# Moving products into the merging steps, zero products ahead of waits, and earlier gate sums in a hybrid decoder layer

## What was changed

The products of keys with queries (`qk`) and the transposes of keys and values (`kt`), with the three VectorE products that read them (PTg, KtG, VtG), move from the start of the chain into merging steps 0 and 1. Products of a zero tile (`still`, 128x512) into the bank that is taken next stand ahead of several waits of TensorE: per block 8 before the projections, 3 before the first setup, 6 before the merging steps of the second chunk (second half), 4 before each of the two norms of `rn`, 5 before the first b branch; 9 ahead of each of the 16 sample value products; 16 and 6 around the last block's norms. The gate sums (`dve_small_g`) go ahead of convolution channel 0. Parts of `setup` come one round later. The group norm keeps its mean in the space of `rtl` and `vnw` in place of `D1`, which PTg now reads later.

```diff
+    def peek(self):
+
+        b = self.ring
+        while b == self.spare:
+            b = (b + 1) % 8
+        if b in self.held:
+            self.wait_ge(*self.held[b])
+        return b
...
+        def pe_warm(E, n):
+            b = E.peek()
+            for _ in range(n):
+                E.e.matmul(pb(b), lhsT=ones_b[:], rhs=still[:], start=True, stop=True)
...
+        MU = [t[:, :].bitcast(F32) for t in (rtl, vnw)]
...
         def pe_soutput(E, b):
+            pe_warm(E, 9)
             E.wait_ge("s_pm", b // 4); E.wait_ge("s_vcb", (b, 3))
...
         def pe_proj(E, blk):
+            pe_warm(E, 8)
             E.wait_ge("norm_T", ((blk, "in"), NT - 1, "k0"))
...
+                if kind == "qkv" and o == 0:
+                    dve_small_g(E, blk)
                 if kind == "qkv":
                     for j in range(CPT):
                         cc = o // 128 + j
...
-                        if cc == SMALL_AT - 1:
-                            dve_small_g(E, blk)
...
         def pe_setup(E, blk, tau):
             key = (blk, tau)
             yield
+            yield
+            if tau == 0:
+                pe_warm(E, 3)
             E.wait_ge("su_g2", key)
...
             E.wait_ge("qkv", (blk, 23))
-            bk = E.take(("kk", key), 1, "n0", key); bqk = E.take(("qk", key), 1, "ptg", key); bt = E.take(("kt", key), 1, "vtg", key)
+            bk = E.take(("kk", key), 1, "n0", key)
             for hh in range(4):
                 h = g * 4 + hh
                 ks = GK[:, h * TB + c0: h * TB + c0 + 128]
-                E.e.matmul(pb(bk, 128, hh * 128), lhsT=ks, rhs=ks, start=True, stop=True)
-                E.e.matmul(pb(bqk, 128, hh * 128), lhsT=ks, rhs=GQ[:, h * TB + c0: h * TB + c0 + 128], start=True, stop=True)
-                E.e.transpose(pbb(bt, 128, hh * 128), ks, ident_b[:])
-                ins = E.e.transpose(pbb(bt, 128, 512 + hh * 128), GV[:, h * TB + c0: h * TB + c0 + 128], ident_b[:])
+                ins = E.e.matmul(pb(bk, 128, hh * 128), lhsT=ks, rhs=ks, start=True, stop=True)
             ins.then_inc(*K.to("kk_mm", key))
...
                 if l == 0:
+                    if tau == NT - 1 and g:
+                        pe_warm(E, 6)
                     E.wait_ge("lv_a", (key, 3)); E.wait_ge("lv_b", (key, 3)); E.wait_ge("mo", (key, 2))
...
                 ins.then_inc(*K.to("v_mm", (key, l)))
+                if l == 0:
+                    b = E.take(("qk", key), 1, "ptg", key)
...
+                if l == 1:
+                    b = E.take(("kt", key), 1, "vtg", key)
...
         def dve_chain(E, blk, tau, g):
...
             if before:
-                E.wait_ge("mo", (before, 2)); E.wait_ge("rec_mm", before)
+                E.wait_ge("mo", (before, 2))
             E.e.tensor_tensor(out=N0[g][:, :], in0=pb(K.bank(("kk", key))), in1=GBm[:, sl], op=ALU.mult).then_inc(*K.to("n0", key))
-            E.e.tensor_tensor(out=PTg[:, sl], in0=pb(K.bank(("qk", key))), in1=D1[:, sl], op=ALU.mult).then_inc(*K.to("ptg", key))
...
             for l in range(3):
                 yield
+                if l == 0:
+                    E.wait_ge("qk_mm", key)
+                    if before:
+                        E.wait_ge("rec_mm", before)
+                    E.e.tensor_tensor(out=PTg[:, sl], in0=pb(K.bank(("qk", key))), in1=D1[:, sl], op=ALU.mult).then_inc(*K.to("ptg", key))
+                if l == 1:
+                    E.wait_ge("kt_mm", key); E.wait_ge("kn_ri", blk)
...
         def pe_rn(E, blk):
             for hf in range(2):
+                pe_warm(E, 4)
                 E.wait_ge("qsq", (blk, hf)); E.wait_ge("rn_sq", (blk, hf))
...
                     if side == "b":
+                        if h0 == 0:
+                            pe_warm(E, 5)
                         E.wait_ge("rn_o", (blk, 0))
```

More of the change, by code:

```diff
@@ L119 @@
                      ("chain_dve", "n0 ptg ktg vtg wa wb mo lv_a lv_b x_a x_b ttf"), ("chain_act", "n0t lv_ca lv_cb v1 v2"),
-                     ("chain_pe", "kk_mm n0t_mm lv_mm v_mm x_mm"), ("rec_pe", "ks_mm vn_mm rec_mm"), ("rec_dve", "rt0 rtl vnw sgm sgu"),
+                     ("chain_pe", "kk_mm n0t_mm lv_mm v_mm x_mm qk_mm kt_mm"), ("rec_pe", "ks_mm vn_mm rec_mm"), ("rec_dve", "rt0 rtl vnw sgm sgu"),
                      ("rec_act", "og sgb"), ("bnorm_act", "rn_sq rn_ln rn_rs gn_b gn_sq gn_mu gn_ln gn_rs"),
@@ L318, in write_program @@
         epsc = sbt("epsc", [128, 3], F32);
+        still = sbt("still", [128, 512])
         plan, NW_PROJ, NW_BRANCH, NW_POST = weight_plan()
@@ L1069, in dve_consts @@
             E.e.tensor_scalar(out=onesq_b[:], in0=ones_f[:], scalar1=1.0 / 256, scalar2=None, op0=ALU.mult).then_inc(*K.to("setup_dve", 1))
-            for t in (SR, SRb, SG, SGb):
+            for t in (SR, SRb, SG, SGb, still):
                 E.e.memset(t[:], 0.0).then_inc(*K.to("setup_dve", t.name))
@@ L1566, in dve_setup @@
             yield
-            yield
         def pe_setup(E, blk, tau):
@@ L1656, in pe_chain @@
                 ins.then_inc(*K.to("v_mm", (key, l)))
+                if l == 0:
+                    b = E.take(("qk", key), 1, "ptg", key)
+                    for hh in range(4):
+                        h = g * 4 + hh
+                        ins = E.e.matmul(pb(b, 128, hh * 128), lhsT=GK[:, h * TB + c0: h * TB + c0 + 128], rhs=GQ[:, h * TB + c0: h * TB + c0 + 128], start=True, stop=True)
+                    ins.then_inc(*K.to("qk_mm", key))
+                if l == 1:
+                    b = E.take(("kt", key), 1, "vtg", key)
+                    for hh in range(4):
+                        h = g * 4 + hh
+                        E.e.transpose(pbb(b, 128, hh * 128), GK[:, h * TB + c0: h * TB + c0 + 128], ident_b[:])
+                        ins = E.e.transpose(pbb(b, 128, 512 + hh * 128), GV[:, h * TB + c0: h * TB + c0 + 128], ident_b[:])
+                    ins.then_inc(*K.to("kt_mm", key))
                 yield
@@ L1713, in dve_chain @@
                 yield
+                if l == 0:
[5 more added lines that the diff above has]
+                    E.wait_ge("kt_mm", key); E.wait_ge("kn_ri", blk)
+                    E.e.tensor_tensor(out=h3(KtG[:, sl]), in0=h3(pbb(K.bank(("kt", key)), 512)), in1=gsm[:, 32 + g * 4:36 + g * 4].unsqueeze(2).to_broadcast([128, 4, 128]),
+                                      op=ALU.mult).then_inc(*K.to("ktg", key))
+                    E.e.tensor_tensor(out=h3(VtG[:, sl]), in0=h3(pbb(K.bank(("kt", key)), 512, 512)), in1=gsm[:, 48 + g * 4:52 + g * 4].unsqueeze(2).to_broadcast([128, 4, 128]),
+                                      op=ALU.mult).then_inc(*K.to("vtg", key))
                 yield
@@ L1893, in act_gn @@
                 if hf == 0:
-                    E.wait_ge("n0", ((blk, NT - 1), 1)); E.wait_ge("ptg", ((blk, NT - 1), 1)); E.wait_ge("ktg", ((blk, NT - 1), 1))
-                E.e.activation(out=D1[:, hf * 512:(hf + 1) * 512], in_=pb(K.bank(("gm", key))), func=AF.Copy).then_inc(*K.to("gn_mu", key))
+                    E.wait_ge("n0", ((blk, NT - 1), 1)); E.wait_ge("vn_mm", ((blk, 0), 1)); E.wait_ge("rec_mm", ((blk, 0), 1))
+                E.e.activation(out=MU[hf], in_=pb(K.bank(("gm", key))), func=AF.Copy).then_inc(*K.to("gn_mu", key))
                 yield
@@ L1913, in dve_gn @@
                     E.wait_ge("su_kd", (blk, NT - 1))
-                E.e.tensor_tensor(out=var, in0=D1[:, hf * 512:(hf + 1) * 512], in1=D1[:, hf * 512:(hf + 1) * 512], op=ALU.mult).then_inc(*K.to("gn_m2", key))
+                E.e.tensor_tensor(out=var, in0=MU[hf], in1=MU[hf], op=ALU.mult).then_inc(*K.to("gn_m2", key))
                 E.wait_ge("gn_m2", key)
@@ L1927, in dve_gn_apply @@
             or4 = OR[:, hf * 4 * TB:(hf + 1) * 4 * TB].rearrange("p (h c t) -> p h c t", c=2, t=TB)
-            rep = lambda t: t[:, hf * 512:(hf + 1) * 512].rearrange("p (h t) -> p h t", t=TB).unsqueeze(2).to_broadcast([128, 2, 2, TB])
+            rep = lambda t: t.rearrange("p (h t) -> p h t", t=TB).unsqueeze(2).to_broadcast([128, 2, 2, TB])
             E.wait_ge("gn_mu", key)
-            E.e.tensor_tensor(out=or4, in0=or4, in1=rep(D1), op=ALU.subtract).then_inc(*K.to("gn_o", (blk, hf, 0)))
+            E.e.tensor_tensor(out=or4, in0=or4, in1=rep(MU[hf]), op=ALU.subtract).then_inc(*K.to("gn_o", (blk, hf, 0)))
             E.wait_ge("gn_rs", key); E.wait_ge("gn_o", (blk, hf, 0))
-            E.e.tensor_tensor(out=or4, in0=or4, in1=rep(GBm), op=ALU.mult).then_inc(*K.to("gn_o", (blk, hf, 1)))
+            E.e.tensor_tensor(out=or4, in0=or4, in1=rep(GBm[:, hf * 512:(hf + 1) * 512]), op=ALU.mult).then_inc(*K.to("gn_o", (blk, hf, 1)))
             E.wait_ge("gn_o", (blk, hf, 1)); E.wait_ge("gate", (blk, "rg", 7)); E.wait_ge("gn_mm", key)
@@ L2098, in pe_gates @@
                 yield from range(NORM_TURNS)
+                pe_warm(E, 16)
                 norm()
+                pe_warm(E, 6)
                 yield
```

## What the kernel has to compute

```python
def gated_delta_chunked(q, k, v, beta, g, s0):
    def step(s, xs):
        qc, kc, vc, bc, gc = xs
        gcum = jnp.cumsum(gc, axis=1)
        gh = jnp.transpose(gcum, (0, 2, 1))
        dg = gh[:, :, :, None] - gh[:, :, None, :]
        gamma = jnp.where(incl, jnp.exp(jnp.where(incl, dg, 0.0)), 0.0)
        kk = jnp.einsum('bihk,bjhk->bhij', kc, kc)
        a = jnp.where(strict, kk * gamma * jnp.transpose(bc, (0, 2, 1))[..., None], 0.0)
        ...
        sol = lax.linalg.triangular_solve(a + eye, rhs, left_side=True, lower=True, unit_diagonal=True)
        u, w = sol[..., :dv], sol[..., dv:]
        v_new = u - jnp.einsum('bhik,bhkv->bhiv', w, s)
        qk = jnp.where(incl, jnp.einsum('bihk,bjhk->bhij', qc, kc) * gamma, 0.0)
        ...
        o = jnp.einsum('bhik,bhkv->bhiv', qh, s) + jnp.einsum('bhij,bhjv->bhiv', qk, v_new)
        g_last = gh[:, :, -1]
        kh = jnp.transpose(kc, (0, 2, 1, 3)) * jnp.exp(g_last[..., None] - gh)[..., None]
        s = jnp.exp(g_last)[..., None, None] * s + jnp.einsum('bhjk,bhjv->bhkv', kh, v_new)
        return s, jnp.transpose(o, (0, 2, 1, 3))

def mixer_block(h, ...):
    proj = (h @ w_in).astype(f32)
    rq, rk, rv, rg, qkv, z, bb, aa, ga, gb = jnp.split(proj, _offsets(IN_SIZES), axis=-1)
    ...
    y_a = (jax.nn.silu(rg) * o_r) @ w_branch_a
    qkv, conv_new = causal_conv(qkv, conv_buf, gdn_conv_w.astype(f32))
    ...
    beta = jax.nn.sigmoid(bb)
    g = -jnp.exp(gdn_a_log.astype(f32)) * jax.nn.softplus(aa + gdn_dt_bias)
    o_g, s_gdn_new = gated_delta_chunked(gq, gk, gv, beta, g, s_gdn.astype(f32))
    ...
    merged = jax.nn.sigmoid(ga) * y_a + jax.nn.sigmoid(gb) * y_b
    return merged @ w_out, s_ret_new, s_gdn_new, conv_new
```

## The kernel as it stood

| what | before |
|---|---|
| time, median of 3 runs (lowest to highest) | 2815.63 us (2815.5 to 2820.04) |
| time of the profiled execution | 2833.03 us |
| its span on the slowest core (core 2) | 2831.5 us |
| spans of the eight cores | 2780.5 to 2831.5 us |
| mean granted TensorE clock, die 0 and die 1 | 0.877 and 0.879 |
| TensorE matmul busy | 2061.3 us (73%) |
| VectorE busy | 1641.0 us (58%) |
| ScalarE busy | 1345.2 us (48%) |
| share of the chain that ended last | PE 38%, DVE 20%, DMA 16%, ACT 12%, issue 11% |

### Its profile

How to read it: one execution, slowest core, us unless ns; L and a number is a source line. 1 busy time by engine, 2 the same in 40 slices (tenths; PEclk the granted TensorE clock), 3 DMA queues, 4 the chain that set the end, 5 groups by cost and what they waited for, 6 DMA issues and landing times.

```text
span 2831.5 us, 57210 instructions; the slowest of 8 cores (2780.5 to 2831.5 us)
## 1 busy us (share of the span) xinstructions
PE 2061.3 (73%) x19157; PEld 1698.7 (60%) x19157; DVE 1641.0 (58%) x3431; ACT 1345.2 (48%) x3169; POOL 158.6 (6%) x297
## 2 busy tenths in 40 slices
PE   3755654667677888777887788767876888788777
PEld 2544544555466667665766577656755676667666
DVE  1424544655445666676666775667667666566532
ACT  1334554445432665356534654456435653665231
POOL 1100000000000000000001000110001000100000
PEclk8887666788888999989998899889997999899988
DMA  9896899588976625673568545772677356735635
GB/s 187 199 218 158 182 179 197 152 192 194 154 195 215 213 89 180 224 276 130 173 211 295 190 135 187 260 256 93 215 249 261 105 185 237 253 104 182 230 122 178
DMA packets 147658, 541.92 MB, mean 191 GB/s; under 512 B 19200, under 2 KB 21456, under 8 KB 146496
## 3 DMA queue, kind: packets, MB, share of 16 engines
q1 hardware_dynamic: 117648, 412.06, 44.1%
q0 software_dynamic: 29728, 126.19, 21.4%
HBM read 541.78 MB, written 75.83 MB: 218 GB/s over the span
## 4 chain that ended last, share of the span: by engine, by line
PE 38%; DVE 20%; DMA 16%; ACT 12%; issue 11%; DVEq 1%; SPq 0%; ACTq 0%; POOL 0%; POOLq 0%
PE PS L451 18%; DMA wslot<-scr 5%; PE PS L460 4%; PE PS L2140 4%; DVE tmpA_p L1361 3%; DMA wslot<-w_in 2%; DMA scr<-wslot 2%; DMA wslot<-sgdn 2%; PE PS L859 2%; DMA WA_p<-cmv 2%; PE PS L1640 1%; DVE WA_p L1710 1%; DVE hnT_p L433 1%; PE PS L1641 1%; DMA mkp<-OG_p 1%
## 5 line engine op out<-in xcount | busy, mean ns | idle before, releaser
L451 PE MATMUL PS<-hnT_p,wslot 128*128 128x256 bf16 x7424 | 948.2, 286 | 171.0 <-DMA wslot<-scr 56.0
L451 PEld LDWEIGHTS PS<-hnT_p,wslot 128*128 128x128 bf16 x7424 | 743.0, 103 | 311.0 <-issue 196.3
L1361 DVE SCALAR_TENSOR_TENSOR tmpA_p<-CIN_p,CF,tmpA_p 128x256 f32<-128x256 f32 x576 | 273.9, 483 | 227.3 <-ACT CIN_p L1298 185.4
L1640 PE MATMUL PS<-WA_p,WB_p 128*128 128x128 bf16 (+1 forms) x512 | 106.8, 266 | 99.0 <-DVE WA_p L1710 29.6
L2140 PE MATMUL PS<-wslot,FA_p 128*128 128x256 bf16 x1408 | 170.3, 275 | 10.1 <-DMA wslot<-scr 10.1
L2265 DVE TENSOR_TENSOR FA_p<-tmpA_p,PS 128x256 bf16<-128x256 f32 x176 | 73.0, 418 | 165.2 <-PE PS L451 102.9
L2140 PEld LDWEIGHTS PS<-wslot,FA_p 128*128 128x128 bf16 x1408 | 135.0, 99 | 28.4 <-issue 13.1
L460 PE MATMUL PS<-wslot,FA_p 128*128 128x256 bf16 x1024 | 136.1, 291 | 13.5 <-DVE FA_p L1996 11.2
L460 PEld LDWEIGHTS PS<-wslot,FA_p 128*128 128x128 bf16 x1024 | 105.0, 104 | 44.8 <-issue 28.5
L2203 ACT ACTIVATE tmpA_p<-PS 128x256 f32<-128x256 f32 x176 | 66.2, 384 | 134.0 <-PE PS L451 133.8
L1640 PEld LDWEIGHTS PS<-WA_p,WB_p 128*128 128x128 bf16 x512 | 53.5, 105 | 124.7 <-issue 120.1
(11 more groups left out here) (437 smaller groups left out, 4288.8 us busy)
## 6 DMA issues: line engine op xcount, KB each, us to landing
wslot<-scr SPq DMA_DIRECT2D x652, 512.0 KB, 5.1
wslot<-w_in POOLq DMA_DIRECT2D x36, 512.0 KB, 15.8
scr<-wslot SPq DMA_DIRECT2D x36, 512.0 KB, 11.9
XF_p<-cmk POOLq DMA_DIRECT2D x32, 512.0 KB, 7.5
wslot<-scr SPq DMA_DIRECT2D x32, 384.0 KB, 5.9
ORX_p<-xp POOLq DMA_DIRECT2D x8, 1024.0 KB, 7.3
XF_p<-xp POOLq DMA_DIRECT2D x8, 1024.0 KB, 7.1
yp<-XF_p POOLq DMA_DIRECT2D x8, 1024.0 KB, 7.3
```

Of the source, the lines that this page charges most:

```text
L451: ins = E.e.matmul(pb(b, ntok), lhsT=wv(t, k, ncols, j * 128, 128), rhs=src[:, k * ntok:(k + 1) * ntok], start=(k == 0), stop=(k == nk - 1))
L1361: E.e.scalar_tensor_tensor(out=CACC[r][:], in0=CIN[cc % 8][:, i:i + TB], scalar=cw[:, i * 24 + cc:i * 24 + cc + 1], in1=CACC[r][:], op0=AL ...
L1640: E.e.matmul(PS[:, ba * 512 + hh * 256 + lo: ba * 512 + hh * 256 + hi], lhsT=wb[:, 0:128], rhs=wa[:, lo:hi], start=True, stop=True)
```

## Timing with the edit

The edit saved 1.3% of the run time.

The changed kernel takes 2783.98 us (median of 4 runs, 2777.74 to 2819.02), the kernel before 2816.59 us in the same comparison. The ratio is 0.9873 with a 95% interval of 0.9856 to 0.989, so 1.3% faster. One of the four runs, 2819.02 us, had one die at a lower clock (0.84 to 0.85, the other at 0.90); ratios leave such slow runs out, medians do not. In a later comparison the ratio was 0.9874 (0.9833 to 0.9915). The profiled execution spans 2777.9 us on its slowest core (core 7), against 2831.5 us before.

The account below looks back on a forecast made before the run. The prediction took handovers between TensorE, VectorE and ScalarE as the bound. Gains of 30 + 20 + 8 + 25 = 83 us, less 20 us for weight waits, left about 63 us: 2815.6 - 63 = 2753 us, range 2712 to 2797 us.

Parts of the forecast that it names:

- the second chunk was priced at nothing: Merging steps, second chunk: TensorE seen busy throughout, so no gain or loss was counted for the moved products.
- 20 us for the first chunk: PTg, KtG, VtG moved into merging steps: 8 x 3.5 us less about 1 us each, 20 us gained.
- The gate sums: 30 us forecast: Ahead of convolution 0, TensorE's 60.9 us wait should nearly vanish; half counted, as VectorE's convolutions remain: 30 us.
- a granted clock of 0.67 "over the wait": TensorE's wait for the gate sums: granted clock read as 0.67 there, against 1.00 in steady work.
- The zero products: 25 us of net gain forecast: TensorE's waits: zero products give back 40 us by the clock and take perhaps 15 us: 25 us net.
- The forecast of the clock: Five TensorE waits per block: clock held up by zero products gives back about 1 us each, 40 us.
- Setup one round later: 8 us forecast: TensorE's 28.1 us wait at L1574: perhaps 8 us filled by setup one round later.
- The 20 us taken off for weights: TensorE's weight transfers, 56.0 us of waits already: part of the gain turns into such waits, 20 us off.
- four gains forecast: Gate sums 30, products moved into merging steps 20, setup one round later 8, zero products 25: 83 us.

## Review

### Why the prediction was right in direction and range, and forecast about twice the measured gain

Forecast were 2753 us (2712 to 2797), a gain of 63 us. Measured were 2783.98 us, a gain of 32.6 us.

**The main cause of the outcome.** The kernel gets 1.3% faster because most of TensorE's wait for the gate sums in front of the convolutions has gone, and because VectorE's PTg, KtG and VtG have left the path in front of the first chunk's squaring. By the traces, as sums over the eight blocks, the convolution stage is 25.3 us shorter (20.9 us with the gate sums alone), the first N0 to the first squaring result of the first chunk 20.0 us, and the second setup to the second chunk's N0 12.8 us. It gains only half of what was forecast for two reasons. The move of the products makes the merging steps of the second chunk longer, which are 33.0 us longer in all. With the move undone in the second chunk alone, this stretch fell from 269.2 to 244.9 us and the median from 2779.14 to 2765.84 us (0.9811 of the time before, 0.9773 to 0.9849, for 0.9874, 0.9833 to 0.9915; the intervals overlap a little). And the zero products, forecast to gain 25 us, gained nothing.

**The step that failed: the second chunk was priced at nothing.** The prediction said that in the merging steps the products "run while VectorE waits for ScalarE's copies", took 20 us for the first chunk, and nothing either way for the second, where TensorE was seen busy throughout. The first half is right: the first chunk won 22.6 us ahead of the squaring and 7.3 us in its merging steps with the move alone, and VectorE took 3.57 us more work in a stretch of one block that became 0.7 us shorter; the gap of 2.30 us that KtG and VtG fill there was a wait for TensorE, though, and not for ScalarE. In the second chunk the move alone lost 29.9 us, and its ratio was 0.9995 (0.997 to 1.0019). Of these 29.9 us, 26.7 fall where KtG and VtG stand, between the merged products of merging steps 0 and 1. Two things meet there. On VectorE KtG and VtG follow the retention branch's group norm and feed-forward work without a gap (3.1 us in a row, with feed-forward work between). On TensorE the moved transposes take a bank of the PSUM ring whose reader stands behind that norm, and 16 feed-forward products, which ran ahead of this wait before, now run behind it and hold up the merging step. TensorE's side ended last, by 1.64 us in one block with the move alone and by 0.33 us in one of the whole change; no run moved one side without the other. PTg's place accounts for 3.1 us. That TensorE is busy there (26.48 of 29.50 us) was seen, and was a reason for a loss, not for zero. The six zero products in that stretch weren't the cause; without them it is 266.2 us for 268.6.

**The gate sums: 30 us forecast, about 21 us found.** The wait went from 60.9 to 5.2 us and the convolution stage, with this part alone, from 559.9 to 539.0 us. About a third of the wait was won, and not half. The prediction read a granted clock of 0.67 "over the wait" from the window 1230 to 1240 us; of this wait of 8.50 us it holds only the last 2.5 us, and else the products behind it. What I had not seen is the ring of PSUM banks: once TensorE is eight banks on, it waits for the bank that holds the sums (28.3 us in all), as the copy out of it still stands behind convolution 4.

**The zero products: 25 us of net gain forecast, none found.** This is the second term that was mis-sized. Alone they made the kernel slower, ratio 1.0056 (1.0031 to 1.008). Taken out of the change, the ratio was 0.9824 (0.9761 to 0.9886), an interval that holds the 0.9873 with them. The forecast of the clock was right in kind: with the change the mean granted clock of the slowest core rose from 0.875 to 0.898, and the other products took 59.1 us less of TensorE's time. But TensorE runs its queue in order and the zero products took 115.0 us of it. At the high clock one takes 0.215 us, as this line of the changed kernel's chain of waits shows (start us, us, what; six products):

```profile
1691.94 1.29 PE PS L480 x6
```

The Trainium skill, page "TensorE: Matmul & The Clock Gate", section "Back-to-back issue gap", gives N/2.4 + 2.5 ns at 2.4 GHz; by that, 512 columns take 215.8 ns, an estimate. The trace agrees. The same page of the Trainium skill, "Why this matters for your kernels", advises against idle gaps between bursts of products. The runs here agree that the clock is held up (0.877 to 0.885 on the cores without the zero products, 0.898 to 0.906 with them), and show that filling the gaps with zeros had no net worth in this kernel.

**Setup one round later: 8 us forecast.** Its stretch shrank by 11.9 us with this part alone, TensorE's wait ahead of the setup products in the whole change from 28.1 to 15.1 us, and the time not measurably (1.0001, 0.9971 to 1.0031).

**The 20 us taken off for weights.** This step was about right. TensorE's waits for weights from the copies in memory went from 56.1 us before to 67.3 and 74.9 us in two profiles of the changed kernel (means of the eight cores), so 11 to 19 us more; those for the first block's weights from 36.4 to 39.3 and 39.8 us. In the range and the direction there is luck all the same: of the four gains forecast, 83 us in sum, 45 us were the move's and the zero products', and alone the one measured nothing and the other a loss. The parts gained more together than alone, and nothing in the prediction said so.

**What stays open.** The four parts run alone change the whole stretch from the first convolution to the end by -16.3 us (gate sums), +6.2 (move), -8.2 (setup) and +5.4 us (zero products), together -12.9 us, while the whole change has -45.6 and -34.3 us in two profiles. Some 10 us of that is the error of one profile. It isn't that zero products only pay once the other waits are short: without any of them the other three parts have -33.9 us together, and -18.3 us as a sum of their single runs. Within the five stretches of the table the parts nearly add up (-22.7 us as a sum, -33.1 and -24.5 us in the two profiles of the whole change, -24.7 us without zero products). The difference lies outside these stretches (+9.8 us as a sum, about -10 us together), and what happens there was not looked into. Nor was it measured how much of the loss in the second chunk is TensorE's order and how much VectorE's row.

### What to carry to other kernels

Before work is moved into another stage "where the engine waits", read that stage once for each of its versions, at the very place in the order where the work will stand. Here VectorE had a gap of 2.30 us at that place in the first chunk and only 0.53 us in the second, where the group norm rides along, though it was idle for 9.2 of 29.5 us in the stretch as a whole. Check the engine that feeds it as well: a product that is put in front of other work and has to wait for a bank holds up what used to run ahead of the wait. Moving in the first chunk only had a median 13 us below that of moving in both. When a wait on a ring of buffers is taken away, look for the next buffer of the ring whose reader still stands late. Zero products that hold the clock up are real work in an in-order queue: price them at their own length at the place where they stand, and time them alone.

### What the runs showed of the hardware that was not expected

After a wait of 8.49 us TensorE took 7.41 us for 48 products of 256 columns; after one of 0.23 us it took 5.62 us, in the changed kernel and with the gate sums alone, where there are no zero products at all. Over all blocks and cores the first start to the last start of these 48 fell from 7.67 to 6.11 us in the changed kernel and to 6.09 us with the gate sums alone. So the shorter wait was worth about 1.6 us in the products behind it beside its own length, and I had priced the two apart. The new wait for the bank of the gate sums has slow products behind it again: with the gate sums alone a wait of 5.08 us, then 7.48 us for 44 products, and a mean clock of 0.74 in the 20 us from the first convolution, as before the change. In the block of the changed kernel shown above, nine zero products stand ahead of a wait of 4.59 us, the first 44 products behind it take 6.63 us, and the clock is 0.91; but over all waits of this kind the two kernels hardly differ (7.0 and 7.1 us from first to last start).

In the second chunk the zero products do show: 16 feed-forward products behind a wait of 2.92 us took 1.85 us from first to last start with six zero products earlier in the stretch, and 2.64 us without them (means of 56 cases each). The stretch up to the first merged product was 9.2 us longer in sum with the six, the next 6.6 us shorter, so there too they took more than they gave.
